# An unused tile of 32 bytes ahead of the region shared by attention, output projection and feed-forward tiles

## The diff under test

One tile of 8 float32 per partition (32 bytes) is declared behind p_own and ahead of the shared region. Nothing reads or writes it. All that is declared behind it begins 32 bytes later; the tiles declared ahead of it stay where they are, and no instruction is added or taken away.

```diff
         conv_in_win, conv_out_win = sb("conv_in_win", [P, W_OWN + 2]), sb("conv_out_win", [P, W_OWN])
         cos_sin_own, p_own = sb("cos_sin_own", [P, 2, NQ_OWN]), sb("p_own", [P, KT_PLE * W_OWN])
+        sb("to_64_bytes", [P, 8])
 
 
         with ExitStack() as att:
```

## The program it belongs to

```python
a = rmsnorm(h, attn_norm_g[i])
z = a @ w_in[i]                       # 1024 -> 2304: q, k, v, gb, gc, u
q = apply_axial_rope(rmsnorm(q, q_norm_g[i]), cos, sin)      # 8 heads of 64
k = apply_axial_rope(rmsnorm(k, k_norm_g[i]), cos, sin)      # 2 heads of 64
o_attn = bidir_gqa(q, k, v)           # softmax(q k / 8) v, no mask
o_conv = gb * dwconv3(gc * u, mix_conv_w[i])
mixed = jnp.concatenate([rmsnorm(o_attn, attn_out_g[i]), rmsnorm(o_conv, conv_out_g[i])], axis=-1)
h = h + mixed @ w_out[i]              # 1024 -> 1024
f = dwconv3(rmsnorm(h, ffn_norm_g[i]) @ w_up[i], ffn_conv_w[i])   # 1024 -> 5632
g, up = jnp.split(f, 2, axis=-1)
h = h + (jax.nn.silu(g) * up) @ w_down[i]                    # 2816 -> 1024
h = h + jax.nn.sigmoid(h @ w_ple_gate[i]) * (p[i] @ w_ple_proj[i])
```

## The kernel as it stood

| what | value |
|---|---|
| median of three runs | 889.99 us |
| time of the profiled execution | 889.74 us |
| its span, slowest core (core 0) | 888.0 us |
| spans of the 8 cores | 882.7 to 888.0 us |
| TensorE matmul busy | 854.5 us, 96% |
| VectorE busy | 557.9 us, 63% |
| ScalarE busy | 334.9 us, 38% |
| GpSimd busy | 52.7 us, 6% |
| share of TensorE in the chain that ended last | 80% |
| share of VectorE in that chain | 13% |
| mean granted TensorE clock, core 0 | 0.988 |

### One profiled run, no edit

One profiled execution on the slowest core, in us unless ns is written; L12 is line 12 of the kernel. 1 busy time (PEld: TensorE's weight loads), 2 busy tenths in 40 slices (PEclk: granted clock), 3 DMA queues, 4 the chain that ended last, 5 costly groups with the idle time before them and its releaser, 6 DMA issues.

```text
span 888.0 us, 12173 instructions; the slowest of 8 cores (882.7 to 888.0 us)
## 1 busy us (share of the span) xinstructions
PE 854.5 (96%) x4676; PEld 723.0 (81%) x4676; DVE 557.9 (63%) x1046; ACT 334.9 (38%) x580; POOL 52.7 (6%) x47
## 2 busy tenths in 40 slices
PE   4997999989999999999999999999999989999998
PEld 3776877778888888888888888887767889999998
DVE  4568899988967777542577776433456864643521
ACT  5335556664444444221344443322223463211310
POOL 2021010020000000000000000000130010000000
PEclk9998999999999999999999999999999998999999
DMA  8233011113322323332133334422039736998961
GB/s 269 73 111 107 25 48 48 48 48 119 96 72 94 95 96 116 128 112 70 52 100 99 106 109 134 138 72 72 25 122 301 218 119 214 280 331 265 317 206 68
DMA packets 31401, 113.75 MB, mean 128 GB/s; under 512 B 4976, under 2 KB 5360, under 8 KB 31088
## 3 DMA queue, kind: packets, MB, share of 16 engines
q1 hardware_dynamic: 31344, 112.98, 40.1%
HBM read 111.22 MB, written 0.44 MB: 126 GB/s over the span
## 4 chain that ended last, share of the span: by engine, by line
PE 80%; DVE 13%; ACT 3%; issue 2%; DMA 1%; SPq 0%; POOL 0%; DVEq 0%; ACTq 0%
PE psA L509 10%; PE psB L509 9%; PE psA L499 9%; PE psA L501 9%; PE psA L500 9%; PE psB L499 9%; PE psB L501 9%; PE psB L500 9%; DVE top L1539 2%; DVE pt_lo L1556 2%; DVE w_lo L1257 1%; DMA h<-in_x 1%; PE psD L805 1%; PE psC L805 1%; PE psC L556 1%
## 5 line engine op out<-in xcount | busy, mean ns | idle before, releaser
L843 ACT CAST w_hi<-raw 128x1024 fp32r<-128x1024 f32 (+1 forms) x94 | 103.1, 1097 | 120.8 <-PE psA L501 69.4
L499 PE MATMUL psA<-in_hi,w_hi 128*128 128x512 f32 x280 | 114.8, 410 | 11.8 <-DVE in_lo L1246 11.8
L1257 DVE TENSOR_TENSOR w_lo<-raw,w_hi 128x1024 fp32r<-128x1024 f32 (+1 forms) x91 | 118.3, 1301 | 4.8 <-ACT w_hi L843 4.5
L499 PE MATMUL psB<-in_hi,w_hi 128*128 128x512 f32 x280 | 112.9, 403 | 0.0
L501 PE MATMUL psA<-in_hi,w_lo 128*128 128x512 f32 x280 | 110.9, 396 | 0.0
L500 PE MATMUL psA<-in_lo,w_hi 128*128 128x512 f32 x280 | 110.6, 395 | 0.0
L501 PE MATMUL psB<-in_hi,w_lo 128*128 128x512 f32 x280 | 109.3, 390 | 0.0
L500 PE MATMUL psB<-in_lo,w_hi 128*128 128x512 f32 x280 | 109.1, 390 | 0.0
L1087 ACT ACTIVATE mix<-mix,vc 128x512 f32<-128x512 f32 (+1 forms) x88 | 48.9, 555 | 138.4 <-DVE mix L1292 81.4
L499 PEld LDWEIGHTS psA<-in_hi,w_hi 128*128 128x128 f32 x280 | 53.9, 193 | 23.4 <-issue 11.9
L501 PEld LDWEIGHTS psA<-in_hi,w_lo 128*128 128x128 f32 x280 | 53.4, 191 | 11.7
(11 more groups left out here) (233 smaller groups left out, 1445.6 us busy)
## 6 DMA issues: line engine op xcount, KB each, us to landing
raw<-in_w_up SPq DMA_DIRECT2D x88, 512.0 KB, 3.6
raw<-in_w_down SPq DMA_DIRECT2D x32, 704.0 KB, 5.2
raw<-in_w_in SPq DMA_DIRECT2D x36, 512.0 KB, 5.2
raw<-in_w_out SPq DMA_DIRECT2D x16, 512.0 KB, 3.9
raw<-in_w_gate SPq DMA_DIRECT2D x16, 512.0 KB, 6.5
h<-in_x SPq DMA_DIRECT2D x4, 512.0 KB, 9.7
mix<-in_w_proj SPq DMA_DIRECT2D x2, 1024.0 KB, 7.1
mix<-mix SPq DMA_DIRECT2D x20, 64.0 KB, 2.0
```

Source lines behind the costliest of these rows:

```text
L499: nc.tensor.matmul(out, hi_w, hi, start=first, stop=False)
L843: nc.scalar.copy(w_hi[g % PARTS][:].rearrange("p k n -> p (k n)")[:, 0:n], raw[ring_of(l, s, k)][:, 0:n]).then_inc(hi_made[s].sem, 1)
L1257: nc.vector.tensor_tensor(w_lo[i][:].rearrange("p k n -> p (k n)")[:, 0:n], raw[ring_of(l, s, k)][:, 0:n], w_hi[i][:].rearrange("p k n -> ...
```

## A guess before measuring

The prediction took TensorE's back-to-back 512-column fp32r matmuls as the bound where the change acts: 720 x 6.7 ns = 4.8 us plus about 0.5 us in attention, so 890.0 - 5.3 = 884.7 us, with 883.0 to 888.2 holding it 8 times in 10.

## Timing with the edit

Run time stayed within half a per cent, down by 0.42%.

With the unused tile the kernel takes 886.03 us (median of 6 runs, 885.42 to 886.77), beside 889.87 us for the kernel before (median of 6). The ratio is 0.9958, with a 95% interval of 0.9947 to 0.9969: some 3.8 us less, by the interval 2.8 to 4.7 us.

What follows compares the result with a forecast made beforehand.

Steps and rivals of the forecast that it cites:

- The price and the path: Down projection: 6.7 ns less between starts of 512-column matmuls, 528 on act_hi and act_lo, all of it on the path.
- The output projection: Matmuls on mix_hi and mix_lo: 192 of them, each to save the same 6.7 ns.
- The reason: Shared region: a moving operand starting off a multiple of 64 bytes costs 6.7 ns per matmul; the change removes it.
- Attention: Some 240 matmuls on k_hi, k_lo, pt_hi, pt_lo: at most 1.6 us, about 0.5 us counted because of VectorE waits.
- act_own: Second layer: 432-byte tiles start at all four 16-byte steps before and after, so no gain.
- The sum: Whole kernel: 4.8 us from 720 matmuls plus about 0.5 us in attention, 5.3 us less in all.
- The two ways to miss: Rival: price lies elsewhere, time stays 890 (within 0.2%: 0.09). Slower: VectorE, ScalarE lose some 10 ns each, 892.5 us (0.03).

## Afterwards

### Why the prediction was right in its time and wrong in its reason

**The price and the path (held).** The prediction read from the starts in the timeline that matmuls of one shape came 226.7 ns apart in the up projection and 233.3 ns apart in the down projection, and forecast that the change removes the 6.7 ns. After it the down projection's matmuls start 226.7 ns apart, and all of it reached the end, as TensorE had no idle time there. From the first to the last matmul on act_hi, which spans both down projections, the first layer went from 242.67 to 239.13 us on every core: 3.5 us for 528 matmuls, forecast 3.5. That is the main cause of the outcome: the 32 bytes change the distance between the weight tiles and the moving tiles of the down projection, and each of its matmuls starts 6.7 ns sooner after the one ahead.

**The output projection (a little less).** Forecast 192 x 6.7 ns = 1.3 us, measured 50.43 to 49.49 us, 0.9 us. The missing part lies in its first 51 matmuls, between which other work of TensorE and waits stand: they take 17.8 us before and after. The starts of the 141 behind them, one right after the other, went from 233.3 to 226.7 ns apart, 32.7 to 31.7 us in all.

**The reason (the step that failed).** The prediction took the 6.7 ns as the price of a moving operand that starts off a multiple of 64 bytes. The runs showed something else: what counted in them is the distance from the stationary tile to the moving one. With in_hi and in_lo left in place, every moving tile on a multiple of 128 bytes and the weight tiles 32 bytes off one, the matmuls on in_hi rose from 389 to 395 or 396 ns, and the stretch from the first to the last matmul on act_hi, which holds both down projections and half of the up projection, took 246.2 us. With the kernel before, whose act_hi starts 32 bytes off a multiple of 64, and the weight tiles moved to the same offset as act_hi, the matmuls on act_hi fell to 389 ns. The gain came with the distance at 90880 bytes, a multiple of 256, and not with the multiple of 64: with an unused tile of 96 bytes the tiles begin on a multiple of 64 as well, and the stretch took 240.4 us, 1.3 us more than with 32 bytes. That the boundary of 64 and the free distance were reached by the same 32 bytes is luck: the weight tiles happen to start a multiple of 256 bytes from where the region then starts.

The trace shows the load of one matmul running beside the matmul ahead of it. The timeline after the change, loads (PEld) and matmuls (PE) together:

```profile
302.98 0.39 PE L500 MATMUL psB<-in_hi,w_hi 128*128 128x512 f32 x1
302.98 0.19 PEld L501 LDWEIGHTS psB<-in_lo,w_hi 128*128 128x128 f32 x1
...
303.20 0.39 PE L501 MATMUL psB<-in_lo,w_hi 128*128 128x512 f32 x1
303.21 0.19 PEld L502 LDWEIGHTS psB<-in_hi,w_lo 128*128 128x128 f32 x1
```

The load of the next matmul's weights starts within 10 ns of the present matmul. The place of the tile that the load reads, against that of the tile that the matmul reads, is what the experiments changed. With the weights moved by 32 bytes and in_hi and in_lo left in place, 24 matmuls of the up projection take from 302.68 to 308.28 us on core 0, 233.3 ns each instead of 226.7. Why the distance counts, no run shows.

**Attention (0.5 us forecast, none came).** The prediction counted k_hi, k_lo, pt_hi and pt_lo, moving operands from the moved region, at up to 1.6 us, and expected 0.5. The stretch is 119.2 to 119.5 us before and after, and the median matmul on k_hi 394 and 393 ns. That agrees with the distance: their stationary tiles, q_st and v_hl, lie in the same region and moved along, and the distances, 16384 bytes from q_st to k_hi and 4096 from v_hl to pt_hi, are multiples of 256 in both kernels. With the tile ahead of act_hi and act_lo alone, attention took 119.2 to 119.3 us too. No run changed the distance within attention, so whether its matmuls would pay is not shown.

**act_own (held).** The prediction expected no gain for the second layer's 108-column matmuls. Their stretch takes 95.9 us before and after, and in every other kernel tried, wherever the region began. The reason given, that the starts of its 432-byte tiles run through all 16-byte steps, was not tested.

**The sum.** Forecast 5.3 us, measured 3.8, inside the range given. The two projections give 4.5. From slowest core to slowest core in the two profiles, spans of 888.0 and 885.0 us, 3.0 is left: -4.5 for the two projections, -0.2 in attention, +1.0 as the first matmul started later (12.1 against 11.2 us), +0.6 from there to attention, +0.3 in the second layer's output projection and up to its down projection, and -0.1 in the rest, which by these rounded terms adds up to -2.9. The first matmul starts anywhere from 9.6 to 12.1 us over the cores before and from 9.9 to 12.2 after, so that term is chance of the run.

**The two ways to miss.** That the price belongs to something else than the boundary was given as a rival and was nearly true: it belongs to a pair of places. The time fell all the same, since the change alters the pair. VectorE and ScalarE slowed by 2 ns in the two steps compared, not by 10: subtracting act_hi takes 684 and 686 ns, and making it 620 and 622 ns.

### What to carry to other kernels

Where TensorE is the bound, read its rate from the starts of consecutive matmuls and compare stages of the same shape: 6.7 ns in 227 look like nothing (the durations were 395 and 389 ns), and 528 of them were 3.5 us. If two such stages differ, look at both operands' starts: here d = 0 between weights and moving tile was free (226.7 ns), 32 bytes either way, +96 and -64 cost the full price, and +64 a third of it. The unused tile by itself cost no time in the stretches whose tiles it left alone (121.8 us for the first half of the up projection before and after), but ask which pair such a tile changes: with weights and moving tiles both 96 bytes past a multiple of 256, or both 192, the matmuls took 389 or 390 ns as with both at 128.

### What was not expected of the hardware

- For fp32r matmuls of 512 columns with a new 128x128 weight load each, the price went with the distance d of the moving from the stationary tile, counted from a multiple of 256 bytes: 0 ns at d = 0 (starts 226.7 ns apart); 6.5 to 6.8 ns at -32, +32, +96 and -64; 2.2 to 2.4 ns at +64. A distance of 128 was not tried.
- At 64 bytes two prices were seen: 125.3 us for the first half of the up projection at -64, against 121.8 at 0, while 528 matmuls on act_hi and act_lo at +64 cost only 1.1 to 1.3 us. Direction and tile changed together here, so which of them counts is open.
- Within one stage the price can fall unevenly on the three products (392, 394 and 399 ns on core 0 with the weights moved by 32 bytes), with the same sum.
- The start of a moving tile by itself did not tell its matmuls' time: those on act_hi, 32 bytes off a multiple of 64 both times, took 395 or 396 ns in the kernel before and 389 ns in it with the weights moved by 224 bytes.
- The granted clock behind the second layer's attention differs from core to core and run to run. The stretch from the first matmul on mix_own to the first on act_own took 59.3 us on cores whose granted clock stayed at 1.00 in it and up to 63.3 on those that had a part at 0.50: five cores and three before, none and eight after; with the tile ahead of act_hi and act_lo alone, two cores took 59.3 and six 61.7 to 63.3. The executions lean towards such a part being more frequent with the change: a mean clock of 0.994 or more was found on 1 of 48 cores in the six runs after, and on 56 of 202 in the 38 runs of the kernel before made beside the experiments (cores above 0.97 counted). The mean span of these cores was 886.0 us before and 883.0 after, 3.0 us less, where the two projections give 4.5. With the unused tile of 64 bytes it was 23 of 66 cores, with 96 bytes 1 of 32, with the weights moved by 32 bytes 0 of 60; no one offset sorts these, the runs were not made side by side, and the cause stays open.
